# A feed-forward up-projection turned from eight block products into Strassen's seven

**Profile.** One profiled execution on the slowest core, in us unless ns is written; L12 is line 12 of the kernel. 1 busy time (PEld: TensorE's weight loads), 2 busy tenths in 40 slices (PEclk: granted clock), 3 DMA queues, 4 the chain that ended last, 5 costly groups with the idle time before them and its releaser, 6 DMA issues. The chain is left out here.

```text
span 5214.7 us, 75884 instructions
## 1 busy us (share of the span) xinstructions
PE 4548.3 (87%) x30629; PEld 2907.8 (56%) x30659; DVE 2280.6 (44%) x3183; ACT 1086.9 (21%) x1971; POOL 312.2 (6%) x443
## 2 busy tenths in 40 slices
PE   8997889777679899999978999577786989999997
PEld 5564345344345466665645646377773556666564
DVE  4798664499611322331022221588785233322102
ACT  1201554444321222220010010222221122222000
POOL 0000000400350000000000000212220000000000
PEclk9998999899879899999989989799997989999998
DMA  2011000799851011111101220521114111111111
GB/s 96 25 39 54 1 1 1 221 371 343 279 175 44 28 36 36 40 43 37 34 17 66 91 96 28 166 51 45 45 36 181 34 29 40 36 36 43 37 37 42
DMA packets 443159, 398.74 MB, mean 76 GB/s; under 512 B 75709, under 2 KB 361957, under 8 KB 438454
## 3 DMA queue, kind: packets, MB, share of 16 engines
q1 hardware_dynamic: 412130, 345.13, 20.8%
q10 hardware_dynamic: 21016, 32.80, 1.9%
q0 software_dynamic: 9728, 16.80, 1.1%
HBM read 341.43 MB, written 53.06 MB: 76 GB/s over the span
## 5 line engine op out<-in xcount | busy, mean ns | idle before, releaser
L2143 PE MATMUL fup_acc<-h,w_up_first 128*128 128x352 f32 x2112 | 635.7, 461 | 28.4 <-ACTq L2150 28.4
L2143 PE MATMUL fup_acc<-h,fup_w 128*128 128x352 f32 x2112 | 632.0, 459 | 0.0
L2143 PEld LDWEIGHTS fup_acc<-h,w_up_first 128*128 128x128 f32 x2112 | 403.0, 191 | 255.2 <-ACTq L2150 30.5
L2143 PEld LDWEIGHTS fup_acc<-h,fup_w 128*128 128x128 f32 x2112 | 401.3, 190 | 223.5
L2186 DVE TENSOR_SCALAR fup_c<-fup_u,taps 128x1072 f32<-128x1072 f32 x88 | 73.7, 837 | 848.8 <-ACT last_u L2163 848.8
L2027 PE MATMUL fdown_acc<-hidden,w_down_first 128*128 128x352 f32 x1056 | 316.9, 462 | 0.0
L2027 PE MATMUL fdown_acc<-hidden,fdown_w 128*128 128x352 f32 x1056 | 314.5, 460 | 2.4 <-DVE h L1946 2.4
L2156 ACT ACTIVATE fup_u<-fup_acc 128x704 f32<-128x704 f32 x88 | 66.8, 759 | 973.3 <-PE fup_acc L2143 973.3
L2027 PEld LDWEIGHTS fdown_acc<-hidden,w_down_first 128*128 128x128 f32 x1056 | 201.8, 192 | 115.4 <-issue 6.0
L2027 PEld LDWEIGHTS fdown_acc<-hidden,fdown_w 128*128 128x128 f32 x1056 | 200.0, 190 | 116.4 <-issue 3.4
L313 PE MATMUL proj_acc<-hT,oT 128*128 128x352 f32 x864 | 258.3, 462 | 6.2 <-SPq L287 6.2
(11 more groups left out here) (581 smaller groups left out, 6874.1 us busy)
## 6 DMA issues: line engine op xcount, KB each, us to landing
scores<-in_cache_sb_k SPq DMA_DIRECT2D x128, 256.0 KB, 5.8
qb<-in_cache_sb_k SPq DMA_DIRECT2D x128, 256.0 KB, 6.1
qi<-in_cache_sb_v SPq DMA_DIRECT2D x128, 256.0 KB, 5.9
ka<-in_cache_sb_v SPq DMA_DIRECT2D x128, 256.0 KB, 6.2
w_up_first<-in_ffn_w_up SPq DMA_DIRECT2D x44, 512.0 KB, 3.7
fup_w<-in_ffn_w_up SPq DMA_DIRECT2D x44, 512.0 KB, 3.8
w_down_first<-in_ffn_w_down SPq DMA_DIRECT2D x8, 1408.0 KB, 7.0
fdown_w<-in_ffn_w_down SPq DMA_DIRECT2D x8, 1408.0 KB, 7.0
```

Source lines behind the costliest of these rows:

```text
L2143: last = pe.matmul(acc[u][:, c, 0:CW], w[u][:, k, :], hT[:, k, c * CW:(c + 1) * CW], start=(k == 0), stop=(k == KD - 1))
```

**Old kernel.**

| what | us |
|---|---|
| median of 3 runs (lowest, highest) | 5221.47 (5214.96, 5222.9) |
| the profiled execution, its own time | 5216.29 |
| span in the profile | 5214.7 |
| TensorE busy in the span | 4548.3 (87%) |
| VectorE busy | 2280.6 (44%) |
| ScalarE busy | 1086.9 (21%) |
| mean granted TensorE clock | 0.928 |

**Computes.**

```
hp = rms_norm(x, norm_ffn_pre[i])                       # x is the residual, width 1024
u = hp @ w_up                                           # 1024 -> 2 * 2816
full = concatenate([prev, u], axis=time)                # two rows of state ahead of each sequence
c = conv_b + sum(conv_w[j] * full[:, j:j + T] for j in range(3))
gate, val = split(c, 2)
y = (gelu(gate) * val) @ w_down                         # 2816 -> 1024
x = x + rms_norm(y, norm_ffn_post[i])
```

**Patch.** The tokens are put in four groups of 264: 256 prompt tokens and 8 tokens of two sample sequences each. Two groups are a half of 528. `h` is written in this order. A block's product is seen as [gate; value] weights (two halves of features) times two halves of the 1024 inputs, times two halves of the tokens: eight products of 4 input tiles x 2 groups. They become seven, in Winograd's form. TensorE's seven products per block run in the order a, d, b, c, a, c, d of four PSUM tiles of two banks; three of the seven add onto a bank that an earlier one began. Here they are called products 1 to 7.

- Four sums of `h` halves, `t1` to `t4` (2112 elements a partition each), are made by VectorE before the loop. `t3` replaces a quarter of `h`; `t1`, `t2` and `t4` lie in the buffer of `x`.
- Four sums of weights, `s1` to `s4` (512 elements a partition), are made by VectorE in every block, also in the buffer of `x`.
- VectorE adds the four results together from PSUM: `u2`, `u3`, and three of the four quarters of `ubuf`, each with a small second instruction for the sample tokens. ScalarE copies bank pair a twice (`p1`, and the first quarter of the gate tile).
- The weights have four buffers (two parities x gate, value) where there were two, and the loop runs over pairs of blocks, its last pair written out on VectorE.
- The residual: `aout` and `ro` write `x` to DRAM in 8 DMAs, one after each add; `fup` waits for all 8 before it overwrites the buffer; `fdown` fetches `x` back behind its third weight tile. In every `stage_out` the fetch now stands behind weight tile 2 and not tile 1.
- `fdown`'s first weight tile lies in the buffer of `x`, and is loaded when product 3 of the last block is done; `fdown` has two weight buffers of its own.

```diff
-                    if fetch is not None:
-                        sp.dma_start(x_in[:, :, :], fetch).then_inc(fetched, 16)
...
+                if n == 2 and fetch is not None:
+                    sp.dma_start(x_in[:, :, :], fetch).then_inc(fetched, 16)
...
+            if save is not None:
+                for k in range(KD):
+                    sp.wait_ge(added, k + 1)
+                    sp.dma_start(save[0][:, k, :], x_out[:, k, :]).then_inc(save[1], 16)
...
         @block.tensor
         def _(pe):
-            with pe.Fori(0, KF) as j:
-                for u in range(2):
...
+            def multiply(n, weights, moving, begin):
+                for g in range(2):
+                    for k in range(HK):
+                        last = pe.matmul(acc[n][:, g, 0:GW], weights[:, k, :], moving[:, k, g * GW:(g + 1) * GW], start=begin and k == 0,
+                                         stop=k == HK - 1, skip_group_check=True)
+                last.then_inc(product, 1)
+            with pe.Fori(0, PAIRS) as i:
+                for par in range(2):
+                    j = 2 * i + par
+                    gate, value = raw[par]
+                    pe.wait_ge(w_loaded[par][0], 16 * (i + 1))
+                    pe.wait_ge(first_done, j + 1)
+                    pe.wait_ge(scaled, 3 * HK)
+                    multiply("a", gate[:, lower, :], b11, True)
+                    pe.wait_ge(mixed, 4 * j + 1)
+                    pe.wait_ge(tmade, 1)
+                    pe.wait_ge(evac, ev(j, 0))
+                    multiply("d", s1, t1, True)
+                    pe.wait_ge(mixed, 4 * j + 2)
+                    pe.wait_ge(tmade, 3)
+                    multiply("b", s2, t2, True)
+                    pe.wait_ge(mixed, 4 * j + 3)
+                    multiply("c", s3, t3, True)
+                    pe.wait_ge(copied, j + 1)
+                    multiply("a", gate[:, upper, :], b21, False)
+                    pe.wait_ge(tmade, 4)
+                    pe.wait_ge(evac, ev(j, 2))
+                    multiply("c", value[:, upper, :], t4, False)
+                    pe.wait_ge(mixed, 4 * j + 4)
+                    pe.wait_ge(evac, ev(j, 4))
+                    multiply("d", s4, b22, False)
...
         @block.scalar
         def _(act):
             act.wait_ge(zeroed, 2)
+            act.sem_inc(first_done, 1)
...
             with act.Fori(0, KF) as j:
+                act.wait_ge(product, done(j, 1))
+                act.wait_ge(evac, ev(j, 0))
+                act.wait_ge(tmade, 4)
+                act.activation(p1, bank("a"), ACT.Copy).then_inc(copied, 1)
...
+                act.wait_ge(product, done(j, 5))
+                act.activation(prompt_cols(0, 0), main(bank("a")), ACT.Copy)
+                act.activation(sample_cols(0, 0), tail(bank("a")), ACT.Copy).then_inc(first_done, 1)
                 act.wait_ge(conved, 2 * j + 3)
                 act.activation(cbuf[0][:, 0:CO], cbuf[0][:, 0:CO], ACT.Gelu_apprx_tanh).then_inc(gelued, 1)
...
+            def one_pair(i, par, last):
+                j = 2 * i + par
+                dve.wait_ge(product, done(j, 0))
+                dve.wait_ge(mixed, 4 * j + 3)
+                mix_weights(par, 3, j)
+                dve.wait_ge(copied, j + 1)
+                dve.wait_ge(product, done(j, 3))
+                dve.wait_ge(evac, ev(j, 0))
+                dve.tensor_tensor(u2, p1, bank("b"), ALU.add).then_inc(evac, 1)
+                dve.wait_ge(product, done(j, 4))
+                dve.wait_ge(evac, ev(j, 1))
+                dve.tensor_tensor(u3[:, :, :], u2, bank("c"), ALU.add).then_inc(evac, 1)
+                dve.wait_ge(evac, ev(j, 2))
+                dve.wait_ge(kept, j + 1)
+                dve.tensor_tensor(prompt_cols(1, 1), main(u3), main(bank("d")), ALU.add).then_inc(evac, 1)
+                dve.tensor_tensor(sample_cols(1, 1), tail(u3), tail(bank("d")), ALU.add).then_inc(evac, 1)
+                if not last:
...
+                    for q in range(3):
+                        mix_weights(1 - par, q, j + 1)
+                dve.wait_ge(product, done(j, 6))
+                dve.tensor_tensor(prompt_cols(1, 0), main(u2), main(bank("c")), ALU.add).then_inc(evac, 1)
+                dve.tensor_tensor(sample_cols(1, 0), tail(u2), tail(bank("c")), ALU.add).then_inc(evac, 1)
+                dve.wait_ge(evac, ev(j, 6))
+                dve.wait_ge(first_done, j + 2)
+                convolve(1, j)
+                dve.wait_ge(product, done(j, 7))
+                dve.tensor_tensor(prompt_cols(0, 1), main(u2), main(bank("d")), ALU.add).then_inc(evac, 1)
+                dve.tensor_tensor(sample_cols(0, 1), tail(u2), tail(bank("d")), ALU.add).then_inc(evac, 1)
+                dve.wait_ge(evac, ev(j, 8))
+                convolve(0, j)
                 dve.wait_ge(gelued, j + 1)
```

More of the change, by code:

```diff
@@ L1951, in store, with stage_out @@
         act.dma_start(self.out_s.rearrange("b w n -> (b w) n"), self.rows[2:18, 0:2 * D_FF]).then_inc(self.stored, 16)
-def stage_out(nc, K, name, src, kt, loads, dst, x_in, x_out, gain, gain_next, fetch=None, first=None, taps=None, ends=None, follow=()):
+def stage_out(nc, K, name, src, kt, loads, dst, x_in, x_out, gain, gain_next, fetch=None, first=None, taps=None, ends=None, follow=(), save=None, lent=False):
     with Stage(nc, name) as s:
-        w = [first if u == 0 and first is not None else s.sb(f"w{u}", [P, kt, P]) for u in range(2)]
+        w = [first if u == 0 and first is not None and not lent else s.sb(f"w{u}", [P, kt, P]) for u in range(2)]
+        w_first = first if lent else w[0]
         square = s.sb("square", [P, 2, T])
@@ L2096, in _, with stage_ffn_up @@
                 dve.reciprocal(inverse[1][0:96, :], inverse[1][0:96, :]).then_inc(inverted, 1)
-def stage_ffn_up(nc, K, name, w_up, x, hT, taps, stateT, last_u, hidden, first, follow):
+GROUPS = 4
+GP, GS = SEQ // GROUPS, NS // GROUPS
+GW = GP + GS
+HALF = 2 * GW
+HK = KD // 2
+PRODUCTS = 7
+def stage_ffn_up(nc, K, name, w_up, x, saved, hT, taps, stateT, last_u, hidden, first, follow):
     W = w_up.rearrange("(k p) n -> p k n", p=P)
@@ new lines, in _ @@
+            for u in range(2):
+                sp.dma_start(raw[1][u][:, :, :], W[:, :, u * D_FF + P:u * D_FF + 2 * P]).then_inc(w_loaded[1][u], 16)
+            with sp.Fori(0, PAIRS - 1) as i:
+                for par in range(2):
+                    j = 2 * i + par
+                    sp.wait_ge(product, done(j, 6))
+                    sp.wait_ge(mixed, 4 * j + 4)
+                    for u in range(2):
+                        sp.dma_start(raw[par][u][:, :, :], W[:, :, bass.ds(j * P + 2 * P + u * D_FF, P)]).then_inc(w_loaded[par][u], 16)
@@ L2129, in _ @@
+            sp.wait_ge(product, done(KF - 1, 3))
             for dst_w, dram in follow:
@@ L2134, in _ @@
         def _(pe):
-            with pe.Fori(0, KF) as j:
[L2136 to L2145, removed]
+            pe.sem_inc(product, 1)
+            def multiply(n, weights, moving, begin):
[5 more added lines that the diff above has]
+            with pe.Fori(0, PAIRS) as i:
+                for par in range(2):
+                    j = 2 * i + par
[21 more added lines that the diff above has]
+                    multiply("d", s4, b22, False)
         @block.scalar
@@ new lines, in _ @@
+            for k in range(HK):
+                scale_half(k, 0)
+                scale_samples(k)
+            for k in range(HK):
+                scale_half(k, 1)
+            for k in range(HK, KD):
+                scale_half(k, 0)
+                scale_half(k, 1)
+                scale_samples(k)
+            dve.wait_ge(scaled, 3 * KD)
+            dve.wait_ge(saved, 16 * KD)
+            dve.tensor_tensor(t1, t3, b11, ALU.subtract).then_inc(tmade, 1)
+            for u in range(2):
+                dve.wait_ge(w_loaded[0][u], 16)
@@ new lines, in _, with convolve @@
+            dve.sem_inc(evac, 1)
+            def convolve(u, j):
+                m = bass.ds(j + u * KF, 1)
+                tap = [taps[:, i, m] for i in range(4)]
+                c = cbuf[u][:, 0:CO]
+                link(dve.tensor_scalar(c, ubuf[u][:, 0:CO], tap[0], tap[3], ALU.mult, ALU.add))
+                link(dve.scalar_tensor_tensor(out=c, in0=ubuf[u][:, 1:1 + CO], scalar=tap[1], in1=c, op0=ALU.mult, op1=ALU.add))
+                link(dve.scalar_tensor_tensor(out=c, in0=ubuf[u][:, 2:2 + CO], scalar=tap[2], in1=c, op0=ALU.mult, op1=ALU.add))
+                dve.sem_inc(conved, 1)
@@ L3456, in build @@
                 stage_out(nc, K, "aout", oT, KD, attention_out_loads(I.att_w_out[0]), h, x_again, x, I.norm_mix_post[0], I.norm_ffn_pre[0],
[L3457 removed]
+                          fetch=K.x_save, taps=F.prepare(), follow=F.follow(), save=F.keep_x)
             F.run(x, h, I.norm_mix_pre[1])
```

145 lines of the change are left out of this document (95 added, 50 removed).

**Outcome.** Change in run time: -2.4%.

The changed kernel takes 5097.45 us (median of four, 5080.16 to 5109.68), the kernel before it 5222.18 (median of four, 5214.96 to 5223.01); the ratio is 0.976, 95% interval 0.973 to 0.980. The forecast was 5094. A second set on another chip gave 5098.91 (six runs, 5082.29 to 5117.36), 0.976 [0.973, 0.978]. The profiled execution took 5087.38, with a span of 5085.7, against 5216.3 and 5214.7 before.

The account below looks back on a forecast made before the run. TensorE's work alone was taken to set the stage's length. Savings of 154 us, less 2 x 11.7 and 2 x 1.9, made -127 us: 5089 from the profiled 5216.3, or 5094 on the median's footing; range 5078 to 5140.

Parts of the forecast that it names:

- The passes: Up-projection loop: 112 passes of 0.222 us a block, 24.9 against 28.4 us; 44 blocks save 154 us (bounds 190 and 52).
- D: Rival: a pass of 264 costs 0.25 us, 18 us saved and 27 lost, within measurement of no change; chance 0.02.
- TensorE unbroken: In the loop every bank returns in time, 0.7 us to spare at product 2, 4 at product 5; no added cost.
- A: Rival: bank pair d returns to product 2 late; at 0.5 us past the slack 22 us more, 5117; chance 0.10.
- The way in: Before each layer's loop: VectorE's new t sums and weight sums delay the first pass by 11.7 us (10.8 to 12.6), twice.
- The way out: After each layer's last product: the tail to the last product for `hidden` is 9.4 against 7.5, 1.9 us more, twice.
- Moved in other stages: Residual saves and fetch, and shifted weight-tile loads, cost nothing; a late tile would cost a few us once.
- B: Rival: TensorE's longer loop code is fetched again at every branch back, 2.4 us 20 times, 48 us, 5143; chance 0.06.
- C: Rival: short gaps at product 2 lower TensorE's clock, 24.4 us more per low-clock block; a quarter gives 5362; chance 0.03.
- The sum: Whole kernel: -154 + 2 x 11.7 + 2 x 1.9 = -127 us, giving 5094 us.

Follow-up runs that it names:

- Experiment 5: Changed kernel with two or four more VectorE sums ahead of the last sum out of bank pair d, which product 2 awaits: 5127.99 and 5190.68 us.
- Experiment 6: Changed kernel with VectorE's scalings and sums before the loop reordered, product 1 starting after 20 or 8 scalings: 5066.73 and 5085.14 us.
- experiment 3: Changed kernel with TensorE's loop body of four blocks in place of two, last pair unrolled: 5097.96 us, ratio 0.975.
- experiment 4: Changed kernel with three or six more VectorE sums ahead of the first sum out of bank pair d, which product 7 awaits: 5101.09 and 5085.82 us.
- experiment 1: Everything of the change but the seven: eight products in the new order, residual in DRAM; 5249.35 us, ratio 1.004 to the kernel before.

**Why the prediction was right, step by step.**

*The passes* (154 us). Each is 0.2225 where 0.222 was read from the rows of 256 and 352 columns, and the 44 blocks save 44 x 3.48 = 153.1. Four waited passes at 0.243, the upper bound, were rightly left. D falls.

*TensorE unbroken* (0.7 us at product 2, 4 at product 5). In the block above, the sample sum ends at 1798.83 and the weights' load starts at 1799.68: 0.85. Product 5 comes 4.2 us after `p1` ends. Experiment 5 priced the first at 0.8 and shows that 1 us more costs 1 us per block, as A had it. A did not come about, but it stood 0.8 us away.

*The way in* (11.7 us). First scaling to first pass is 23.26 us in layer 0 and 23.27 in layer 1, against 12.13: 11.1. (The bounds of 10.8 and 12.6 were a little wider than the terms given for them, which come to 11.2 and 12.4.) A `t` sum is 2.36 where 2.33 was estimated; the four weight and `t` sums follow each other with less between them. Experiment 6 adds what the step did not see. Of the 11 us, 10 were the order of VectorE's work and not its amount: the same sums and scalings, in the order in which the products need them, cost 1.

*The way out* (1.9 us). This term was mis-sized: the tail is 4705.85 - (4694.06 + 16 x 0.2225) = 8.23, or 0.7 more than 7.5, where 1.9 was forecast. The chain was the one forecast, with less between its links. In the unrolled last pair the convolution's three instructions begin 0.87 and 1.37 us apart, where in the loop it is 0.99 and 1.48. So from one instruction to the next it is 0.12 and 0.11 us less outside the loop than inside, and two convolutions stand in the chain: that is 0.5 of the 1.2 us. `hidden` starts 0.03 us after gelu ends, where 0.2 was counted; the rest isn't traced.

*Moved in other stages* (nothing). The down-projections are 366.95 against 366.46 and 356.66 against 355.77, 1.4 us in sum. The fetch of the residual took 19.0 us to landing, not 13.9, beside the weight tiles, in a stage of 319 us of passes:

```profile
fdown_w<-in_ffn_w_down SPq DMA_DIRECT2D x6, 1408.0 KB, 6.9
oT<-x_between SPq DMA_DIRECT2D x1, 4224.0 KB, 19.0
```

*The rivals.* B's condition was absent (experiment 3); by the rule cited from the Trainium skill ("Runtime: NRT & Kernel Launch", Instruction fetch mechanics), a branch back beyond two pages stalls, and no such stall shows at a body of four blocks either; its other figure, room for 2048 instructions, holds the 896 matmuls and loads of four blocks, and the runs agree with that one. C's mechanism did not appear: the first 3.41 us after the idle of 25 us run at 0.58, as they did at 0.50 before, and from 1800 to 2290 us all is at 1.00. (Its 24.4 us for a block at the low clock lies between the 22.8 that six passes in 3.40 us give and the 24.9 of a doubled block.)

*The sum.* -153.1 + 22.2 + 1.5 = -129.4 us against a forecast of -127, and 129 between the profiled executions. All steps but the way out came within 1.2 us. That the median of four lies only 3 us from 5094 is partly luck, since the four runs span 30 us. The one thing that the prediction lacked was in neither stage. A median of the changed kernel stands on two groups of times, 5080 to 5092 and 5105 to 5118, and five of its ten runs fell into each, while the four of the kernel before stood beside the first set were all in its lower one. The profiled executions of both had the cheap case, with `lw` at the low clock and `lg` at the full one. Whether the change makes the dear case likelier is open. It came in 5 of 10 runs of the changed kernel, 8 of 22 of its variants in experiments 3, 4 and 6, 9 of 12 with eight products, and 15 of 53 of the kernel before, of which 6 of 11 on one chip alone. Only the profiled runs show the stage; the others are sorted by their times.

**What to carry to other kernels.**

A change that takes passes off a saturated TensorE is worth the passes, read from neighbouring widths at the same clock, as long as every bank returns in time; look for the return with the least to spare (which reader waits for which emptying, not which bank), since behind it each us costs one per block. When a new preparation has several steps, ask which consumer needs each and when, before asking how long they are in sum: here the order alone was worth 20 of 22 us. And compare stages before medians: a stage that nobody touched moved by 30 us, which is more than a reordered way in is worth.

**What the runs showed of the hardware.**

**A busy TensorE at the low clock.** In `lw`'s or `lg`'s second products TensorE is busy without a gap for 26 or 69 us, and the granted clock is 0.55 or 0.51 (its level of 1.2 GHz nearly throughout). With the same passes over 128 rows of contraction in place of 64, or of 128 and 32, neither stage is long in any of the three profiled executions that have them. Few rows alone don't bring it about: `la`'s second products, over 64 rows, take 14.44 us in every profile, and `lw`'s took 14.44 in four of the eleven without full rows. In these eleven it is `lw` alone six times, `lg` alone four times and both once (experiment 1), and never neither; what decides between them is not explained. The Trainium skill ("TensorE: Matmul & The Clock Gate", What's actually happening) says that the clock is set by how busy the engine has been recently. TensorE is busy through both windows here, and by that sentence neither would be at the low clock; the measurement, 0.55 and 0.51, differs and decides.

**Alternating heights cost time at the full clock.** Passes of 352 columns take 0.301 us over 64 rows and over 128 alike (14.44 / 48), but 0.394 each where 128 and 32 rows alternate (37.80 / 96), and 0.299 (28.66 / 96) when the 32 are filled to 128.

**A wait of 5.90 us brought the low clock back** and cost 1.6 us (experiment 6); one of 1.75 us in every block did not (experiment 5).
